# Decoder layer on eight cores: cross attention's weights loaded inside the latent attention, key tensors first at its entry, row scatters in pairs

## The diff under test

At the entry of phase_b the queries are requested first, then the two gains and w_out's staged half; VectorE writes KTo and KTr without a weight ahead of them, and scales w_out's half at step ("out", 0, 0). w_out's staging tiles are now laid over cw_o. cw_q and cw_o are allocated ahead of phase_b. cw_q is loaded through those staging tiles at steps ("out", 0..7, 3) and scaled on VectorE at ("out", 2..9, 0); cw_o is loaded by GpSimd's queue with conversion to bf16 at ("out", 12..19, 3). In phase3 cw_kv is loaded by GpSimd's queue with conversion, unscaled, and its gain is applied to the transposed memory tile m_T; the join between the weights is gone. The eight scatters of a routing group are issued two at a time in steps 23 to 26.

```diff
@@ -135,7 +135,7 @@
         for a in list(late):
             out.append((a[0], a[1]))
             a[1] += 1
-            if a[1] == 24:
+            if a[1] == 23 + group:
                 late.remove(a)
         for a in list(active):
             out.append((a[0], a[1]))
@@ -847,22 +847,22 @@
                 w_out = p2("w_out", [128, 8, 1024], BF16)
                 QT = p2("QT", [128, 4, 6, 128], BF16, 2)
                 d_q = sigs.new("q_in", 2)
-                w_ld, wo_ld = sigs.new("gain_ret"), sigs.soft("w_out")
+                w_ld, wo_sc, wo_ld = sigs.new("gain_ret"), sigs.new("w_out_scaled"), sigs.soft("w_out")
                 gn = p2("gn", [128, 4])
-                stage = p2("stage2_", [128, 1024], F32, 4)
-                sp.dma_start(out=gn[:], in_=gn_d[:, :]).then_inc(*w_ld.up(16))
-                act.wait_ge(*w_ld.all())
-                dve.wait_ge(*w_ld.all())
+                stage = [cw_o[:, 2 * c:2 * c + 2, :].rearrange("p a n -> p (a n)").bitcast(F32) for c in range(4)]
+                st_ld = sigs.new("stage_in", 4)
                 for i in range(2):
                     sp.dma_start(out=QT[i][:].rearrange("p t c n -> p t (c n)"), in_=q_d[:, 4 * i:4 * i + 4, :]).then_inc(*d_q[i].up(16))
+                sp.dma_start(out=gn[:], in_=gn_d[:, :]).then_inc(*w_ld.up(16))
+                sp.dma_start(out=g_cross[:], in_=g_cross_d[:, :]).then_inc(*w_ld.up(16))
                 for c in range(4):
-                    pool.dma_start(out=w_out[:, c, :], in_=w_out_d[:, c, :]).then_inc(*wo_ld.up(16))
-                wo_cast = load_scaled([(w_out[:, c, :], w_out_d[:, c, :], gn[:, c - 4:c - 3], 1024) for c in range(4, 8)], stage, "p2")
-
+                    sp.dma_start(out=stage[c], in_=w_out_d[:, 4 + c, :]).then_inc(*st_ld[c].up(16))
 
                 KTo = p2("KTo", [128, S], BF16)
                 kz, ko = sigs.new("zero_over"), sigs.new("rope_parts")
                 pool.memset(KTo[0:64, :], 0.0).then_inc(*kz.up())
+                for c in range(4):
+                    pool.dma_start(out=w_out[:, c, :], in_=w_out_d[:, c, :]).then_inc(*wo_ld.up(16))
                 dve.tensor_copy(out=KTo[64:128, :], in_=KTr[64:128, :]).then_inc(*ko.up())
                 dve.wait_ge(*ko(1))
                 dve.memset(KTr[64:128, :], 0.0).then_inc(*ko.up())
@@ -947,6 +947,13 @@
                         if ev[0] == "out" and ev[2] == 0:
                             if ev[1] + 4 < NT:
                                 load(ev[1] + 4)
+                        elif ev[0] == "out" and ev[2] == 3 and ev[1] < 8:
+                            c = ev[1]
+                            if c < 4:
+                                sp.wait_ge(*wo_sc(c + 1))
+                            else:
+                                sp.wait_ge(*cq_sc(c - 3))
+                            sp.dma_start(out=stage[c % 4], in_=cw_q_d[:, c, :]).then_inc(*st_ld[c % 4].up(16))
                         elif ev[0] == "pv" and ev[2] == 3 and ev[3] == 4 * ev[1] + 3 and ev[1] + 2 < NB:
                             i = ev[1]
                             sp.wait_ge(*B.full(("qk", i, 3, 4 * i + 3)))
@@ -957,6 +964,10 @@
                         if ev[0] == "out" and ev[2] == 3:
                             pool.wait_ge(*B.full(("o1", ev[1])))
                             cast_experts(1)
+                            if 12 <= ev[1] < 20:
+                                c = ev[1] - 12
+                                pool.wait_ge(*cq_sc(8))
+                                pool.dma_start(out=cw_o[:, c, :], in_=cw_o_d[:, c, :]).then_inc(*cwo_ld.up(16))
 
                 def pb_pe():
                     def evacuated(key):
@@ -968,8 +979,7 @@
                     for ev in order:
                         if ev == ("out", 0, 2):
                             pe.wait_ge(*wo_ld.all())
-                            for s in wo_cast:
-                                pe.wait_ge(*s.all())
+                            pe.wait_ge(*wo_sc(4))
                         if ev[0] == "qk":
                             _, i, h, j = ev
                             key, q = ("qk", i, h, j), QT[i % 2]
@@ -1056,6 +1066,16 @@
                             dve.wait_ge(*rcs.all())
                             dve.tensor_scalar(out=a_b[i % 2][:, s, h * 128:(h + 1) * 128], in0=B[key][:, 0:128], scalar1=rcp[i % 2][:, s:s + 1],
                                               scalar2=None, op0=ALU.mult).then_inc(*B.empties(key))
+                        elif ev == ("out", 0, 0):
+                            dve.wait_ge(*w_ld.all())
+                            for c in range(4):
+                                dve.wait_ge(*st_ld[c](16))
+                                dve.tensor_scalar(out=w_out[:, 4 + c, :], in0=stage[c], scalar1=gn[:, c:c + 1], scalar2=None, op0=ALU.mult).then_inc(*wo_sc.up())
+                        elif ev[0] == "out" and ev[2] == 0:
+                            c = ev[1] - 2
+                            if 0 <= c < 8:
+                                dve.wait_ge(*st_ld[c % 4](16 * (c // 4 + 2)))
+                                dve.tensor_scalar(out=cw_q[:, c, :], in0=stage[c % 4], scalar1=g_cross[:, c:c + 1], scalar2=None, op0=ALU.mult).then_inc(*cq_sc.up())
                         elif ev[0] == "out" and ev[2] == 1:
                             t = ev[1]
                             key = ("aoT", t)
@@ -1080,6 +1100,10 @@
 
         tables()
         phase_a()
+        cws = es.enter_context(ExitStack())
+        cw_q, cw_o = (cws.enter_context(nc.sbuf_tensor("s_" + n, [128, 8, 1024], BF16, side="right")) for n in ("cw_q", "cw_o"))
+        g_cross = cws.enter_context(nc.sbuf_tensor("s_g_cross", [128, 8], F32, side="right"))
+        cq_sc, cwo_ld = keep.new("cw_q_scaled"), keep.soft("cw_o")
         phase_b()
         pkv.close()
 
@@ -1105,30 +1129,23 @@
                         return sb(name, shape, dt, stack)
                     return [sb("%s%d" % (name, i), shape, dt, stack) for i in range(n)]
 
-                cw_q, cw_o = p3("cw_q", [128, 8, 1024], BF16), p3("cw_o", [128, 8, 1024], BF16)
                 KcT, Vc = p3("KcT", [128, 4, 2, 256], BF16), p3("Vc", [128, 2, 4, 257], BF16)
                 mg, cqg, ckg = p3("mg", [128, 1024]), p3("cqg", [128, 256]), p3("ckg", [128, 256])
-                stage = p3("stage3_", [128, 1024], F32, 2)
-                g_cross, g_mem = p3("g_cross", [128, 8]), p3("g_mem", [128, 8])
+                g_mem = p3("g_mem", [128, 8])
                 w_rt = p3("w_rt", [128, 8, 36])
 
-                w_ld, wo_ld, vc_mk = sigs.new("small3"), sigs.soft("cw_o"), sigs.new("vc_ones")
+                w_ld, kv_ld, vc_mk = sigs.new("small3"), sigs.soft("cw_kv"), sigs.new("vc_ones")
                 for t_, src in ((b_rt, b_rt_d.partition_broadcast(128)), (mg, mg_d.partition_broadcast(128)), (cqg, cqg_d.partition_broadcast(128)),
-                                (ckg, ckg_d.partition_broadcast(128)), (g_cross, g_cross_d[:, :]), (g_mem, g_mem_d[:, :]), (w_rt, w_rt_d[:, :, :])):
+                                (ckg, ckg_d.partition_broadcast(128)), (g_mem, g_mem_d[:, :]), (w_rt, w_rt_d[:, :, :])):
                     sp.dma_start(out=t_[:], in_=src).then_inc(*w_ld.up(16))
-                pool.memset(Vc[:], 1.0).then_inc(*vc_mk.up())
-                for c in range(8):
-                    pool.dma_start(out=cw_o[:, c, :], in_=cw_o_d[:, c, :]).then_inc(*wo_ld.up(16))
-                act.wait_ge(*w_ld.all())
                 dve.wait_ge(*w_ld.all())
-                load_scaled([(cw_q[:, c, :], cw_q_d[:, c, :], g_cross[:, c:c + 1], 1024) for c in range(8)], stage, "p3")
 
                 with ExitStack() as ms:
                     cw_kv = p3("cw_kv", [128, 8, 2048], BF16, None, ms)
-                    pool.wait_ge(*wo_ld.all())
-                    join()
-                    kv_cast = load_scaled([(cw_kv[:, c, a:a + 1024], cw_kv_d[:, c, a:a + 1024], g_mem[:, c:c + 1], 1024)
-                                           for c in range(8) for a in (0, 1024)], stage, "p3m")
+                    for c in range(8):
+                        pool.dma_start(out=cw_kv[:, c, :], in_=cw_kv_d[:, c, :]).then_inc(*kv_ld.up(16))
+                    pool.memset(Vc[:], 1.0).then_inc(*vc_mk.up())
+                    act.wait_ge(*vc_mk(1))
                     m_f, m_b, m_T = p3("m_f", [128, 1024], F32, None, ms), p3("m_b", [128, 1024], BF16, None, ms), p3("m_T", [128, 8, 128], BF16, None, ms)
                     m_j = p3("m_j", [128, 1024], BF16, None, ms)
                     kc_f, kc_sq = p3("kc_f", [128, 4, 256], F32, None, ms), p3("kc_sq", [128, 4, 256], F32, None, ms)
@@ -1175,7 +1192,7 @@
                             if mt:
                                 dve.wait_ge(*B.full(("mkv", 0, 3)))
                             pv = B[("mT", mt)][:].bitcast(BF16).rearrange("p (c n) -> p c n", n=128)
-                            dve.tensor_copy(out=m_T[:], in_=pv).then_inc(*B.empties(("mT", mt)))
```

(18 more changed lines are left out.)

## The computation

```python
x = x + jnp.concatenate([a_out, r_out], axis=-1) @ w_out[l]      # a_out: latent attention, r_out: retention
hc = rms_norm(x, cross_norm_g[l])
m = rms_norm(mem, mem_norm_g[l])
x = x + memory_cross_attention(hc, m, cross_w_q[l], cross_w_kv[l], cross_q_qk_g[l],
                               cross_k_qk_g[l], cross_w_o[l])
hm = rms_norm(x, moe_norm_g[l])
x = x + hierarchical_moe(hm, router_w_group[l], router_b_group[l], router_w_expert[l],
                         router_b_expert[l], expert_w_gate[l], expert_w_up[l], expert_w_down[l])

def memory_cross_attention(h, m, w_q, w_kv, q_qk_g, k_qk_g, w_o):
    q = rms_norm((h @ w_q).reshape(B, S, CROSS_HEADS, CROSS_HEAD_DIM), q_qk_g)
    kv = m @ w_kv
    k = rms_norm(kv[..., :D_MODEL].reshape(B, M, CROSS_HEADS, CROSS_HEAD_DIM), k_qk_g)
    v = kv[..., D_MODEL:].reshape(B, M, CROSS_HEADS, CROSS_HEAD_DIM)
    s = jnp.einsum('bshd,bmhd->bhsm', q, k, preferred_element_type=jnp.float32) * (CROSS_HEAD_DIM ** -0.5)
    p = jax.nn.softmax(s, axis=-1).astype(v.dtype)
    o = jnp.einsum('bhsm,bmhd->bshd', p, v).reshape(B, S, D_MODEL)
    return o @ w_o
```

## Baseline

| what | value |
|---|---|
| time, median of 3 runs | 2844.23 us (2828.63 to 2942.93) |
| time of the profiled execution | 2826.16 us |
| span of its slowest core (core 1; the cores 2798.2 to 2824.6) | 2824.6 us |
| busy share PE / DVE / ACT / POOL | 65% / 42% / 42% / 31% |
| mean granted TensorE clock of core 1 | 0.850 |
| last instruction of the stage before latent attention issued at | 730.16 us (the store of q_s) |
| first instruction of phase_b | 735.08 us (load of gn) |
| last store of phase_b issued at | 1313.99 us |
| first instruction of phase3 | 1322.12 us (load of b_rt) |
| stretch 1322 to 1370: PE busy, DMA share, granted clock | 0.00 us, 0.64, 0.50 |
| stretch 1370 to 1416: PE busy, DMA share, granted clock | 0.00 us, 0.63, 0.50 |

### Profiler output for the unedited kernel

The page is one execution under the profiler, slowest core; times in us unless marked ns, Lnnn a source line. Parts: engine busy times, 40 slices in busy tenths (PEclk is TensorE's granted clock), DMA queues, the critical chain, the costliest instruction groups (busy, mean ns, idle before and its releaser), DMA issues.

```text
span 2824.6 us, 45986 instructions; the slowest of 8 cores (2798.2 to 2824.6 us)
## 1 busy us (share of the span) xinstructions
PE 1824.6 (65%) x12561; PEld 1047.7 (37%) x12561; DVE 1191.5 (42%) x3322; ACT 1190.8 (42%) x2425; POOL 888.7 (31%) x986
## 2 busy tenths in 40 slices
PE   0377777777299999994058778668771788878000
PEld 0144333333155555551025445445441344434000
DVE  5266666666332211111136655555653232323334
ACT  0356555655256677770124333333320444434000
POOL 4166566656200000001012232233222344443432
PEclk9998899999599999997579888879885899999555
DMA  4744444443465433324614254245232977887999
GB/s 121 211 95 99 101 100 95 100 99 74 114 168 132 117 98 87 74 63 100 193 56 105 62 119 112 72 101 142 74 97 83 314 275 278 292 297 259 306 321 324
DMA packets 138291, 418.74 MB, mean 148 GB/s; under 512 B 26423, under 2 KB 51639, under 8 KB 132416
## 3 DMA queue, kind: packets, MB, share of 16 engines
q0 software_dynamic: 56000, 185.67, 27.5%
q1 hardware_dynamic: 68224, 179.80, 19.2%
q10 hardware_dynamic: 13824, 50.34, 4.8%
HBM read 446.11 MB, written 184.55 MB: 223 GB/s over the span
## 4 chain that ended last, share of the span: by engine, by line
PE 35%; DMA 18%; DVE 17%; issue 12%; ACT 7%; POOL 6%; POOLq 1%; ACTq 1%; DVEq 1%; SPq 1%; another core or an unknown queue 0%; PEldq 0%
DMA s_xrow<-xs_s,s_xidx 7%; DMA s_y<-ys_s,s_pos 6%; PE bank L996 5%; PE bank L1021 4%; PE bank L982 4%; PE bank L1809 4%; PE bank L983 3%; PE bank L463 3%; PE bank L1408 3%; PE bank L1824 2%; PE bank L1367 2%; DVE s_qc_b L1529 1%; DVE s_sm L1520 1%; DVE s_junk3d L1518 1%; PE bank L1422 1%
## 5 line engine op out<-in xcount | busy, mean ns | idle before, releaser
L1033 ACT ACTIVATE s_PTt<-bank,s_rsk 128x512 bf16<-128x512 f32 (+1 forms) x576 | 354.3, 651 | 155.1 <-DVE s_x2t L1072 79.8
L463 PE MATMUL bank<-s_w_all,s_xT 128*128 128x512 bf16 (+1 forms) x1280 | 323.5, 413 | 26.1 <-ACT s_xT L551 21.4
L996 PE MATMUL bank<-s_Vaug,s_PTt 128*128 128x129 bf16 x2112 | 220.9, 221 | 25.9 <-ACT s_PTt L1033 25.6
L982 PE MATMUL bank<-s_QT,s_KTn 128*128 128x512 bf16 (+1 forms) x576 | 209.6, 364 | 39.9 <-DVE s_KTr L868 39.8
L996 PEld LDWEIGHTS bank<-s_Vaug,s_PTt 128*128 128x128 bf16 x2112 | 162.7, 98 | 146.5 <-issue 41.1
L1809 PE MATMUL bank<-s_wall,s_XsT 128*128 128x512 bf16 x768 | 206.1, 417 | 4.0 <-ACT s_XsT L1835 3.3
L463 PEld LDWEIGHTS bank<-s_w_all,s_xT 128*128 128x128 bf16 x1280 | 131.9, 106 | 202.7 <-issue 98.6
L1907 DVE TENSOR_TENSOR s_hid<-bank,s_sa 128x256 bf16<-128x256 f32 x96 | 40.8, 425 | 303.7 <-ACT s_sa L1840 257.8
L1835 ACT COPY s_XsT<-bank 128x1024 bf16<-128x1024 bf16 x96 | 97.4, 1015 | 151.2 <-PE bank L1801 120.9
L1754 POOL DMA_INDIRECT s_wall<-ewb_all,s_widx x96 | 95.7, 997 | 197.3 <-PE bank L1824 182.1
L1367 PE MATMUL bank<-s_cw_q,s_hcT 128*128 128x512 bf16 x512 | 146.8, 451 | 11.7 <-DVE s_rq L1492 9.6
(11 more groups left out here) (342 smaller groups left out, 4040.7 us busy)
## 6 DMA issues: line engine op xcount, KB each, us to landing
ys_s<-s_yt SPq DMA_DIRECT2D x96, 512.0 KB
s_xt<-x SPq DMA_DIRECT2D x32, 512.0 KB, 3.5
ewb_all<-ew_g POOLq DMA_DIRECT2D x32, 512.0 KB, 7.5
ewb_all<-ew_u POOLq DMA_DIRECT2D x32, 512.0 KB, 7.5
ewb_all<-ew_d POOLq DMA_DIRECT2D x32, 512.0 KB, 7.5
s_x2t<-x SPq DMA_DIRECT2D x32, 512.0 KB, 4.0
x_s<-s_x2t ACTq DMA_DIRECT2D x32, 512.0 KB, 6.9
s_x3t<-x_s SPq DMA_DIRECT2D x32, 512.0 KB, 6.3
```

The source lines that it names most:

```text
L463: mm = pe.matmul(B[key][:, 0:n], lhsT=xT[b][:, c, :], rhs=w_all[:, c, a:a + n], start=(c == 0), stop=(c == 7))
L982: pe.matmul(sv, lhsT=KTn[:, h, ks], rhs=q[:, r0:4, h, :], start=True, stop=False)
L996: mm = pe.matmul(B[key][:, 0:129], lhsT=pt[:, (s - r0) * 128:(s - r0 + 1) * 128], rhs=Vaug[:, j, h, :], start=(j == 0), stop=(j == 4 * i + s))
L1033: act.activation(out=PTt[m % 4][:, 0:n], in_=B[key][:, 0:n], func=AF.Exp, scale=rsk[:, j, h:h + 1]).then_inc(*B.empties(key))
```

## Expected

In the changed stretches nothing computes: TensorE waits for weights and late key tensors, VectorE for GpSimd. Terms -20, -59, -25 and +5 sum to -99 on 2844, so 2745, stated as 2740 us, between 2708 and 2772.

## Timing with the edit

Faster: a run takes 3.2% less time than it did.

| | before | changed |
|---|---|---|
| time, median | 2840.28 us (2828.63 to 2942.93, 4 runs) | 2745.43 us (2736.62 to 2755.83, 4 runs) |
| ratio, 95% interval | 1 | 0.9681 [0.9625, 0.9736] |
| profiled execution / its span | 2826.16 / 2824.6 us (core 1) | 2742.13 / 2740.6 us (core 6) |
| busy PE / DVE / ACT / POOL | 65 / 42 / 42 / 31% | 66 / 44 / 43 / 33% |

The changed kernel is 3.2% faster. In some executions of these kernels the cores of one die run slower as a whole, which is where highest values such as 2942.93 come from; the ratios leave them out. The engines do the same work as before (TensorE 1824.6 and 1817.2 us, VectorE 1191.5 and 1193.3 us); what went away is idle time. The table places it. Each row is the time between two instructions, taken on each core from the timeline of the profiled execution; the numbers are the medians of the 8 cores, in us.

What follows compares the result with a forecast made beforehand.

Steps and rivals of the forecast that it cites:

- the entry of cross attention: From stage entry to the first cw_kv product: only cw_kv's 8 MB stay in the way, product near 1361, -59 us.
- 12 MB of float32 weights: Entry of cross attention: the forecast's count of weights, of which only cw_kv's 8 MB would stay in the way.
- The start of the latent attention: Latent attention entry: VectorE's copy and fill end near 741, so TensorE starts 23.5 us sooner; net -20 us.
- 4 us where the first output tile would wait for w_out: Latent attention: some 4 of the 23.5 us go back at the first output tile, as w_out's bytes are the same.
- The scatters: 32-tile pipeline: 34 us of VectorE's waits come from GpSimd being occupied; issuing scatters in pairs gives -25 us.
- The moved work: Attention stage: eight scalings on VectorE and 8 MB of reads moved in; +5 us for stalls of the in-order queues.
- The strongest way to the other side: Attention: VectorE or GpSimd waits at 16 moved loads, 7 us each, 112 us in all, giving 2858; no own chance given.

Runs made afterwards that it cites:

- the weights back: Changed kernel with the cw_q and cw_o loads back at the entry of cross attention, ahead of the first cw_kv product; two comparable executions took 2763.91 and 2779.46 us.

## Review

### Why the prediction was right, and which of its terms were off

The prediction was 2740 us with a range of 2708 to 2772; the kernel took 2745.43 us, 0.9681 [0.9625, 0.9736] of the time before.

- The main cause of the 95 us is the entry of cross attention: the first product with cw_kv no longer stands behind cw_q, cw_o, the scaling and a join. From the attention's last store to that product the kernel before took 101.3 us and the changed one 42.9, 58.4 us less (medians of the 8 cores); the forecast was 59. In that stretch the DMA engines were the bound (busy share 0.92 in the changed kernel, and 0.90 to 1.04 with cw_q and cw_o loaded first), so what decides is which bytes stand ahead of that product. With cw_kv converted in GpSimd's queue, but cw_q and cw_o still ahead of it, the stretch took 77.2 us: 24.1 us are worth the converting queue, the missing scaling and the missing join together, 34.3 the cleared place, part of them because the memory rows stood in SyncE's queue behind cw_q. With the same 8 MB in the same stage but behind cw_kv the stretch took 45.7 us and the kernel 2744.53: loading them in the attention was not needed for it.
- That the forecast of this entry met the gain within 1 us is in part luck. It priced cw_kv at an estimated 28.6 us of all DMA engines, and 24.6 were measured; so it had the product 47 us behind the attention's last store, and it came after 42.9. And it took the time before from core 1, where the stretch was 106.5 us and not the median 101.3. The two cancel; on core 1 itself the gain was 64.0. It also counted 12 MB of float32 weights where cw_q, cw_o and cw_kv are 16.8 MB, a number that the sum does not use.
- The start of the latent attention was forecast 23.5 us sooner, because VectorE writes the key tensors at once, less 4 us where the first output tile would wait for w_out. It came 17.7 us sooner, and both terms were off. Nothing went back: VectorE scaled w_out without waiting, and the attention stage took 548.7 us against 548.4. Instead the copy of the rotary keys, counted as if alone, was held up by GpSimd's fill beside it, 4.65 us in place of 1.22; with the fill made to wait for the copy the start came 3.3 us sooner still (and only there did VectorE wait for w_out, 1.1 to 3.0 us on four cores). The other 2.5 us are again core 1, 34.7 us from the store of q_s to the first scores against a median of 32.1. With the weights put back ahead of the key tensors the start was late again (33.6 us in place of 14.4) and the attention took 548.8.
- The scatters were forecast at 25 us and brought 24.7, in the 32-tile pipeline (617.4 to 592.7 us). With all eight in one row again, and nothing else changed, it took 616.9 us and the kernel 2769.7. VectorE's waits for GpSimd's small pow operations ahead of the normed queries qc_b, 77.9 us against 50.0 on one core, are the mechanism; where the granted clock stayed the same the difference was 15 to 18 us, so part of the 24 came with a higher clock, which the forecast did not name.
- The moved work was charged 5 us for stalls and cost nothing that shows: the attention stage took 548.7 us with it, 548.4 in the kernel before and 548.9 with the 16 transfers and eight scalings taken out again. VectorE found each of the scalings' tiles landed, on every core. In place of the charge 7 us appeared elsewhere. 2.4 are where the memory's keys are made: 1.1 in the two tensor_tensor operations that now apply the gain (1.22 us each, before 0.69 for a plain copy), and the rest goes along with TensorE's granted clock (not tested apart), which over that stretch was 0.70 to 0.76 on the cores of the kernel before and 0.65 or 0.66 on five cores of the changed one. Those five took 43.1 to 44.8 us, the other three, at 0.70, 41.9 to 42.6. And 4.5 are in the last three stretches, whose code is unchanged, as large as these differ from kernel to kernel.

The strongest way to the other side that was named, a wait of 7 us at each of the 16 moved loads and 2858 us in all (2857 by its own rounded terms), did not come up: the longest idle time of TensorE in the attention stage behind its start was 1.37 us on the slowest core.

### What to carry to other kernels

At the entry of a stage, ask which bytes its first dependent product needs and request those first, in a queue that nothing else blocks; what the stage needs later can run under its first computation, which here was as good as loading it a stage earlier (2744.53 us against 2745.43). In an in-order queue an operation that waits for a late transfer, or a long row of descriptors, holds up every small operation behind it, so place it where nobody waits or cut it into portions that fit the gaps. Read the worth of each part from stretches between two fixed instructions on every core, in the forecast as well, since one core can be 5 us off the median: where the code was the same, the attention's stretch differed by 0.3 us between these kernels and the pipeline's by 2.4, while the experts' differed by 17 and hid such parts in the totals.

### What the runs showed of the hardware beyond that

A bf16 copy of 64x4096 on VectorE and a GpSimd fill beside it run one after the other: on 31 of 32 cores where they began within 0.07 us the copy took 4.65 us in place of 1.22, and on one the fill took 4.60 in place of 3.50. A VectorE fill beside the same GpSimd fill is not held up (3.47 us in both cases). And conversion in GpSimd's queue was not dear: over 70 us with both kinds in flight (core 3 with the weights back, 1305 to 1375) it kept all engines busy for 54.9% to write 6.29 MB of bf16 from twice as many bytes of float32, and the plain transfers for 32.4% to bring 6.20 MB. That is 3.1 us per MB read against 3.7. These shares hold the time that packets wait for each other, so they are no fixed prices: with cw_q and cw_o behind cw_kv (core 3, 1336 to 1378) the same sum gave 3.3 for the converting transfers and 2.9 for the plain ones. The DMA view of the first window:

```profile
q0 software_dynamic: 2304, 6.29, 54.9%
q1 hardware_dynamic: 2304, 6.20, 32.4%
```
